# Input laid out with the model dimension along partitions; a 512-column projection first, token rows and constants asked for later, the recurrence's first steps later

**Trace summary.** The page is one execution under the profiler, slowest core; times in us unless marked ns, Lnnn a source line. Parts: engine busy times, 40 slices in busy tenths (PEclk is TensorE's granted clock), DMA queues, the critical chain, the costliest instruction groups (busy, mean ns, idle before and its releaser), DMA issues. The chain is left out here.

```text
span 2279.7 us, 21884 instructions
## 1 busy us (share of the span) xinstructions
PE 2057.9 (90%) x8173; PEld 1336.6 (59%) x8173; DVE 1292.2 (57%) x2032; ACT 814.4 (36%) x1772; POOL 275.5 (12%) x271
## 2 busy tenths in 40 slices
PE   8999999989988999967787898899787899999997
PEld 7888888844444444422333344444333898999886
DVE  6555565455555555546566555556645766575555
ACT  6455565222221222212222222122222565355553
POOL 0000000011121112122121111211213000000000
PEclk9999999999999999989999999999999999999999
DMA  7555556499999999999999999999999755466662
GB/s 246 155 168 165 164 197 241 151 425 428 428 428 427 427 428 427 427 427 415 426 410 428 427 428 427 427 424 428 414 428 407 234 167 166 133 204 197 187 199 75
DMA packets 90777, 729.90 MB, mean 320 GB/s; under 512 B 10512, under 2 KB 10768, under 8 KB 53680
## 3 DMA queue, kind: packets, MB, share of 16 engines
q0 software_dynamic: 37440, 536.89, 55.6%
q1 hardware_dynamic: 53232, 191.63, 25.9%
HBM read 724.28 MB, written 4.19 MB: 320 GB/s over the span
## 5 line engine op out<-in xcount | busy, mean ns | idle before, releaser
L1524 PE MATMUL bank<-ring,work 128*128 128x512 f32 x2032 | 962.1, 618 | 183.4 <-ACT work L1625 180.7
L1828 DVE CUSTOM_DVE_ANT_0 ring<-ring,mix_t 128x2048 f32<-128x2048 f32 x256 | 586.9, 2293 | 545.9 <-DMA ring<-in_peer_rows_dram,work 544.5
L1524 PEld LDWEIGHTS bank<-ring,work 128*128 128x128 f32 x2032 | 375.3, 194 | 691.6 <-issue 379.9
L490 DVE TENSOR_TENSOR ring_r<-ring,ring_r 128x1024 fp32r<-128x1024 f32 (+2 forms) x300 | 334.6, 1145 | 297.9 <-ACT ring_r L469 297.6
L1712 POOL DMA_INDIRECT ring<-in_peer_rows_dram,work x254 | 261.7, 1030 | 1482.0 <-PE bank L1524 942.6
L1617 ACT ACTIVATE work<-work 128x1 f32<-128x1 f32 x256 | 51.9, 203 | 943.6 <-DVE work L1828 943.5
L523 PE MATMUL bank<-ring_r,mix_r 128*128 128x512 f32 (+1 forms) x1152 | 364.3, 392 | 0.0
L469 ACT ACTIVATE ring_r<-ring 128x1024 fp32r<-128x1024 f32 (+2 forms) x300 | 289.2, 994 | 173.7 <-DMA ring<-in_w_out_dram 53.3
L523 PE MATMUL bank<-ring_r,act_r 128*128 128x512 f32 (+1 forms) x768 | 268.8, 384 | 0.0
L523 PEld LDWEIGHTS bank<-ring_r,mix_r 128*128 128x128 f32 x1152 | 214.7, 188 | 43.3 <-DVE ring_r L490 1.0
L520 PE MATMUL bank<-act_r,ring_r 128*128 128x256 f32 (+1 forms) x1136 | 215.7, 285 | 1.4 <-DVE mix_r L565 1.4
(11 more groups left out here) (411 smaller groups left out, 1267.5 us busy)
## 6 DMA issues: line engine op xcount, KB each, us to landing
ring<-in_w_in_dil_dram SPq DMA_DIRECT2D x72, 512.0 KB, 3.5
ring<-in_w_out_dram SPq DMA_DIRECT2D x64, 512.0 KB, 3.6
ring<-in_w_in_mo_dram SPq DMA_DIRECT2D x48, 384.0 KB, 3.5
h<-in_w_query_dram SPq DMA_DIRECT2D x15, 1024.0 KB, 11.3
ring<-in_w_in_gla_dram SPq DMA_DIRECT2D x24, 512.0 KB, 3.7
ring<-in_w_in_ml_oz_dram SPq DMA_DIRECT2D x24, 512.0 KB, 3.6
h<-in_xa_wkv_dram SPq DMA_DIRECT2D x8, 1024.0 KB, 22.2
ring<-in_w_in_lru_dram SPq DMA_DIRECT2D x16, 512.0 KB, 4.2
```

Source lines behind the costliest of these rows:

```text
L490: dve.tensor_tensor(low(c), raw(c), plain(high(c)), ALU.subtract).then_inc(k.weights_low, 1)
L1524: m = pe.matmul(B[c][:, :], diag[:, d % 2, :], slots[:, d % DEPTH, 1, c * 512:(c + 1) * 512], start=first, stop=last)
L1828: dve.tensor_tensor_reduce(row, row, xn[:, t, :], 1.0, 0.0, ALU.mult, ALU.add, dots[:, p, j:j + 1]) \
```

**Starting point.**

| | us |
|---|---|
| median of 3 runs | 2283.34 (2282.64 to 2284.58) |
| the profiled execution | 2281.52 |
| its span, first to last instruction | 2279.7 |
| PE busy | 2057.9 (90%) |
| DVE busy | 1292.2 (57%) |
| ACT busy | 814.4 (36%) |
| POOL busy | 275.5 (12%) |

**Computes.**

```python
def first_block(x, norm1_g, w_in, ...):
        xn = rms_norm(x, norm1_g[l])          # x * rsqrt(mean(x*x) + eps) * gain
        h = xn @ w_in[l]
        qa, ka, va, gdf, gdb, ra, qd, kd, vd = jnp.split(h, split_points, axis=-1)
        oa = gla_mixer(qa, ka, va, gdf, gdb, ra, ...)   # gated linear attention, 2 directions
        od = dilated_mixer(qd, kd, vd, ...)
        x = x + jnp.concatenate([oa, od], axis=-1) @ w_out[l]
        x = x + peer_ffn(rms_norm(x, norm2_g[l]), ...)  # gathers rows of 16384 experts
```

**Change tried.** The host also lays out x with the model dimension along partitions (`x_t`), and SP loads that in four pieces of 512 KB, interleaved with the first weight chunks. PE's 32 transposes are gone; ACT and DVE read `x_t` from SBUF. The token rows come later (2 MB in one DMA, asked for at tick 1.5) into a free part of `h`, where each engine squares 2048 columns in one instruction at tick 3. The other constants are asked for at tick 2. An early Copy on ACT brings the table load forward. The order of chunks is now: 0 and 1 of gla block 0, 2 and 3 the gates, 4 to 9 the rest of block 0. Chunks 0 to 3 wait for 2, 4, 8 and 16 low parts of x. The recurrence's steps up to the copies of q and k sit 0.5 to 1.5 ticks later.

```diff
@@ norm1_beside @@
+    x_t = shaped(k.x[:, :], KC, T)
+    rows_at = mem.h3[:, :, H_VD - D:H_VD]
+    TICKS = [-AHEAD + (b + 1) / PER_TICK for b in range(4)]
     def load(sp):
         yield -AHEAD
-        sp.dma_start(k.const[:, 0:FIRST_CONSTS], ins["consts"][:, 0:FIRST_CONSTS]).then_inc(ident_in, 16)
-        for b in range(4):
-            if b == 2:
-                yield TICKS[b]
-            sp.dma_start(k.x3[:, :, cols(b)], x_rows[:, :, cols(b)]).then_inc(x_in[b], 16)
-        yield -AHEAD + 4
+        sp.dma_start(k.const[:, 0:FIRST_CONSTS], ins["consts"][:, 0:FIRST_CONSTS]).then_inc(gain_in, 16)
+        for b, tick in enumerate(TICKS):
+            yield tick
+            sp.dma_start(x_t[:, part(b), :], ins["x_t"][:, part(b), :]).then_inc(x_in[b], 16)
+        yield 1.5
+        sp.dma_start(rows_at, ins["x"].rearrange("(t p) d -> p t d", p=P)).then_inc(rows_in, 16)
+        yield 2
         sp.dma_start(k.const[:, FIRST_CONSTS:], ins["consts"][:, FIRST_CONSTS:]).then_inc(const_in, 16)
-    def tensor(pe):
...
-                    m = pe.transpose(turn_at(kc)[:, t * P:(t + 1) * P], k.x3[:, t, kc * P:(kc + 1) * P], k.c("ident"))
+    def pool(gp):
+        yield -AHEAD
+        gp.memset(k.sums[:, 0:1], 0.0).then_inc(table_ready, 1)
     def scalar(act):
+        act.activation(k.sums[:, 1:2], k.sums[:, 0:1], ACT.Copy)
...
-                act.activation(x_hi[:, kc, :], turn_at(kc), ACT.Copy, scale=gain[:, kc:kc + 1]).then_inc(x_high, 1)
+                act.activation(x_hi[:, kc, :], x_t[:, kc, :], ACT.Copy, scale=gain[:, kc:kc + 1]).then_inc(x_high, 1)
+        yield 3
+        act.wait_ge(rows_in, 16)
+        act.activation(rows_at[:, 0, :], rows_at[:, 0, :], ACT.Square, accum_out=mem.ss1[:, 0:1]).then_inc(squared_act, 1)
         act.wait_ge(meaned, 1)
         act.activation(mem.sd1, mem.ms1, ACT.Sqrt).then_inc(rooted, 1)
-        yield 3
+        yield 4
         act.wait_ge(inverted, 1)
     def vector(dve):
...
+        yield 3
+        dve.wait_ge(rows_in, 16)
+        x = rows_at[:, 1, :]
+        dve.tensor_tensor_reduce(x, x, x, 1.0, 0.0, ALU.mult, ALU.add, mem.ss1[:, 1:2]).then_inc(squared_dve, 1)
+        dve.wait_ge(squared_act, 1)
+        dve.wait_ge(squared_dve, 1)
+        dve.tensor_scalar(mem.ms1, mem.ss1, 1.0 / D, EPS, ALU.mult, ALU.add).then_inc(meaned, 1)
+        yield 3.5
         dve.wait_ge(rooted, 1)
         dve.reciprocal(mem.rstd1, mem.sd1).then_inc(inverted, 1)
@@ gla_beside: the ticks of its first steps @@
PE:  logits 2 -> 3.5, sums 4 -> 5.5, tails 5 -> 6.5, turns 8 -> 9
ACT: Exp and Ln 2 -> 3.5, 4 -> 5.5, 5 -> 6.5, 6 -> 7, q copy 8 -> 9, k copy 9 -> 9.5
DVE: L929 to L932 2 -> 3.5, 4 -> 5.5, 5 -> 6.5, q 6 -> 7, k 7 -> 8
@@ first_block @@
-    order = [c for job in (gates, gla, dil) for c in job.in_order()] + out1.in_pairs()
+    order = gla.in_order()
+    order[2:2] = gates.in_order()
+    order += dil.in_order() + out1.in_pairs()
-    const_in = norm1_beside(k, mem, beside, stream)
+    const_in = norm1_beside(k, mem, beside, stream, ((0, 2), (1, 4), (2, KC // 2), (3, KC)))
@@ lay_out @@
+    a["x_t"] = np.ascontiguousarray(i["x"][0].T.reshape(KC, P, T).transpose(1, 0, 2))
```

More of the change, by code:

```diff
@@ L629, in __init__ @@
         self.top, self.den = area.take(DIL_H, NT), area.take(2, DIL_H, NT)
-        self.ms1, self.sd1, self.rstd1 = (area.take(NT) for _ in range(3))
+        self.ss1, self.ms1, self.sd1, self.rstd1 = (area.take(NT) for _ in range(4))
         area = Area(x[:, :])
@@ L656, in out_lo, with norm1_beside @@
         return self.act_r[:, at, :]
-def norm1_beside(k, mem, beside, stream, name="norm1"):
-    B, gain, ins = k.banks, k.c("norm1_g"), k.ins
+def norm1_beside(k, mem, beside, stream, need_at, name="norm1"):
+    gain, ins = k.c("norm1_g"), k.ins
     x_hi, x_lo = shaped(k.mix_r[:, :], KC, T), shaped(k.act_r[:, :], KC, T)
[L668 to L671, removed]
-    x_in = [k.sem(f"{name}_x_in{b}") for b in range(4)]
[L673 to L677, removed]
+    x_t = shaped(k.x[:, :], KC, T)
+    rows_at = mem.h3[:, :, H_VD - D:H_VD]
+    gain_in, const_in, rows_in, x_high, x_low, squared_act, squared_dve, meaned, rooted, inverted = (
+        k.sem(f"{name}_{n}") for n in ("gain_in", "const_in", "rows_in", "x_high", "x_low", "squared_act", "squared_dve",
+                                       "meaned", "rooted", "inverted"))
+    x_in = [k.sem(f"{name}_x_in{b}") for b in range(4)]
+    table_ready = k.sem(f"{name}_table_ready")
+    TICKS = [-AHEAD + (b + 1) / PER_TICK for b in range(4)]
+    part = lambda b: slice(4 * b, 4 * b + 4)
@@ L679, in load @@
     def load(sp):
         yield -AHEAD
-        sp.dma_start(k.const[:, 0:FIRST_CONSTS], ins["consts"][:, 0:FIRST_CONSTS]).then_inc(ident_in, 16)
-        for b in range(4):
-            if b == 2:
-                yield TICKS[b]
-            sp.dma_start(k.x3[:, :, cols(b)], x_rows[:, :, cols(b)]).then_inc(x_in[b], 16)
-        yield -AHEAD + 4
-        sp.dma_start(k.const[:, FIRST_CONSTS:], ins["consts"][:, FIRST_CONSTS:]).then_inc(const_in, 16)
-    def tensor(pe):
[L690 to L697, removed]
-                    m = pe.transpose(turn_at(kc)[:, t * P:(t + 1) * P], k.x3[:, t, kc * P:(kc + 1) * P], k.c("ident"))
-                if kc % 2:
-                    m.then_inc(x_turned, 1)
+        sp.dma_start(k.const[:, 0:FIRST_CONSTS], ins["consts"][:, 0:FIRST_CONSTS]).then_inc(gain_in, 16)
@@ L702, in scalar @@
     def scalar(act):
+        yield -AHEAD
+        act.wait_ge(table_ready, 1)
+        act.activation(k.sums[:, 1:2], k.sums[:, 0:1], ACT.Copy)
         for b, tick in enumerate(TICKS):
@@ L705, in scalar @@
             if b == 0:
-                act.wait_ge(ident_in, 16)
+                act.wait_ge(gain_in, 16)
+            act.wait_ge(x_in[b], 16)
             for kc in range(4 * b, 4 * b + 4):
-                act.wait_ge(x_turned, kc // 2 + 1)
-                act.activation(x_hi[:, kc, :], turn_at(kc), ACT.Copy, scale=gain[:, kc:kc + 1]).then_inc(x_high, 1)
[L710 to L714, removed]
+                act.activation(x_hi[:, kc, :], x_t[:, kc, :], ACT.Copy, scale=gain[:, kc:kc + 1]).then_inc(x_high, 1)
+        yield 3
+        act.wait_ge(rows_in, 16)
+        act.activation(rows_at[:, 0, :], rows_at[:, 0, :], ACT.Square, accum_out=mem.ss1[:, 0:1]).then_inc(squared_act, 1)
         act.wait_ge(meaned, 1)
         act.activation(mem.sd1, mem.ms1, ACT.Sqrt).then_inc(rooted, 1)
-        yield 3
+        yield 4
         act.wait_ge(inverted, 1)
@@ L722, in vector @@
             yield tick
+            if b == 0:
+                dve.wait_ge(gain_in, 16)
             for kc in range(4 * b, 4 * b + 4):
                 dve.wait_ge(x_high, kc // 2 * 2 + 2)
-                dve.scalar_tensor_tensor(x_lo[:, kc, :], turn_at(kc), gain[:, kc:kc + 1], x_hi[:, kc, :].bitcast(F32),
+                dve.scalar_tensor_tensor(x_lo[:, kc, :], x_t[:, kc, :], gain[:, kc:kc + 1], x_hi[:, kc, :].bitcast(F32),
                                          ALU.mult, ALU.subtract).then_inc(x_low, 1)
[L727 to L738, removed]
+        yield 3
[6 more added lines that the diff above has]
+        yield 3.5
         dve.wait_ge(rooted, 1)
@@ L743, in norm1_beside @@
     beside.load.append(load)
-    beside.tensor.append(tensor)
+    beside.pool.append(pool)
     beside.scalar.append(scalar)
     beside.vector.append(vector)
-    for n in range(2):
-        stream.chunks[n].needs = [(x_low, KC // 2 * (n + 1))]
+    for p, parts_in in need_at:
+        stream.chunks[p].needs = [(x_low, parts_in)]
     return const_in
@@ L790, in tensor @@
     def tensor(pe):
-        yield 2
+        yield 3.5
         pe.wait_ge(const_in, 16)
@@ L796, in tensor @@
             pe.matmul(B[4 + t][:, :], gd_t[:, t * P:(t + 1) * P], up, start=True, stop=True).then_inc(logits, 1)
-        yield 4
+        yield 5.5
         pe.wait_ge(la_ready, 1)
@@ L803, in tensor @@
             pe.matmul(B[6 + t][:, :], k.c("same"), la[:, t, :], start=True, stop=True).then_inc(tails, 1)
-        yield 5
+        yield 6.5
         pe.wait_ge(tails_out, 2)
@@ L811, in tensor @@
         m.then_inc(tails, 1)
-        yield 8
+        yield 9
         pe.wait_ge(q_done, 2)
@@ L893, in scalar @@
         act.activation(shaped(decay.rearrange("p a b c d -> p (a b c d)"), 16), B[6][:, 0:16], ACT.Exp).then_inc(dec_done, 1)
-        yield 6
+        yield 7
         act.wait_ge(summed, 1)
@@ L901, in scalar @@
             act.activation(q_t[:, d, :, :].rearrange("p a b -> p (a b)"), B[4 + d][:, :], ACT.Copy).then_inc(q_out, 1)
-        yield 9
+        yield 9.5
         for d in range(2):
@@ L948, in vector @@
                                      grow[:, :, d * 256:(d + 1) * 256], ALU.mult, ALU.mult).then_inc(q_done, 1)
-        yield 7
+        yield 8
         for d in range(2):
```

**Effect.** The edit hardly moved the run time (+0.3%).

The changed kernel took 2290.9 us (median), the kernel before 2283.64 us beside it. The ratio is 1.003, with a 95% interval from 1.0021 to 1.004: slower by 7.3 us, with 4.8 to 9.1 as its bounds. Its profiled span is 2288.4 us, against 2279.7.

What follows compares the result with a forecast made beforehand. PE bounds the kernel from 28 us on. Second halt's end 51.1, matmuls 2.06, sums 3.04 and L809 give 57.9 against 52.46, 5.4 us later; clock 1.0 makes 6.4: 2289.7 us, 8 in 10 within 2281.0 to 2293.5.

Steps and rivals of the forecast that it cites:

- Both halts: PE stands 4.7 us at L796 for the constants, then 7.3 us in chunk 10 for ACT's copy of bank 0.
- Landing: DMA queue: with token rows ahead, the constants land at 32.9 us and chunk 11 at 35.5.
- 0.9 us that I gave back: Landing: x arrives in 4 KB runs; 401 instead of 307 GB/s from 4 to 8 us returns 0.38 MB.
- chain on DVE and ACT: From S through squares, root, chunk 12's parts, norm, Exp, Ln, chunk 13's high part and half the copies: S + 14.5, 51.1.
- S: Time when ACT has chunk 11's high part: landing 35.5 plus 1.1, 36.6 us.
- over 3 us for the constants: Sign that the prediction is right: L796 waits over 3 us for the constants.
- The clock: PE runs at the lower clock after the second halt: between 0 and 3.4 us lost, 1.0 taken.
- milestone: Chunk 11's start on PE, 52.46 us before; its lead or lag should reach the kernel's end unchanged.
- A: Only the constants' halt, ACT at the copy in time: 1.9 us earlier, 2281.4 us; chance 0.13.
- B: No halt, constants there at 28.2 too: 6.7 us earlier, 2276.6 us; chance 0.07.
- C: The gain is kept and lost elsewhere, about zero: 2283 us; chance 0.06.
- D: The recurrence's later steps stop PE as well, at L820: some 4 us more, 2294 us; chance 0.06.

Runs made afterwards that it cites:

- short rows: Changed kernel with only columns 0 to 511 of the token rows loaded and squared, 1.57 MB less: 2284.46 us, kernel before 2283.41.
- swapped requests: Changed kernel with the two late requests exchanged, constants at tick 1.5 and token rows at tick 2: 2291.33 us, kernel before 2283.41.
- quicker head: Changed kernel with 18 idle matmuls ahead of chunk 0 on PE: 2290.7 us, kernel before 2283.91.
- filling the halts: Changed kernel with idle matmuls, 8 ahead of the wait for the constants and 22 ahead of that for bank 0: 2288.41 us, kernel before 2283.41.
- banks run: Changed kernel, but the gates' chunk no longer turns the banks, so block 1 gets banks 2 and 3: 2286.86 us, kernel before 2283.41.
- kept start: Changed kernel without token rows, squares of x_t on ACT, sums on DVE and PE, gates not turning banks, idle matmuls first, earlier recurrence steps: 2279.54 us, before 2283.18.

**Why the prediction was right, point by point.**

**The forecast** was 2289.7 us, with 8 in 10 between 2281.0 and 2293.5; measured are 2290.9.

**The sign and the mechanism** held. Both halts are where I put them, released by what I named, and the second is followed from chunk 11's landing to the copy as I followed it.

**Landing.** I said 35.5 for chunk 11; its high part began at 35.48. Constants: 32.9 said, 32.94 measured. That it fits to 0.1 us is in part luck. The 0.9 us that I gave back stood for 401 GB/s from 4 to 8 us; 354 were measured, which is worth 0.5 us, and most of the rest came from 407 instead of 401 GB/s behind it. The short rows show that these bytes are the cause, the swapped requests that their order isn't.

**The chain on DVE and ACT.** S was 36.6 said and 36.44 measured (L705's start); the copy began 13.5 us later, where I had 13.85, and PE went on 14.2 later, where I had 14.5. The table loads showed no drain: L872's load begins 0.02 us behind Exp's end at 46.72 (45.66 + 1.06), and Ln 0.01 us behind the load. The figure of the Trainium skill ("ScalarE: Activation LUTs", section "What ACT_TABLE_LOAD costs"), which would have given 2291, has to give way to the trace, though the time came out near it.

**The first halt** was 1.9 us and not 4.7, the second 5.1 and not 7.3. Of my signs, "over 3 us for the constants" failed. For the first halt the term that failed is PE's early work: chunk 0 started at 9.11 instead of 8.5 and ran at the low clock, 0.43 us a matmul where I had 0.229, so PE came at 31.0 and not at 28.2. For the second it is the clock behind the first halt: I had the gate logits and chunk 7 at full speed, they took 2.08 and 4.25 us instead of 1.91 and 2.75, and PE came to the bank at 45.6 and not at 43.8. The swapped requests show it from the other side: without the first wait PE was at the bank at 42.3. The lengths of the halts were wrong, their ends right (50.66 against 51.1), and only the ends count: the quicker head and the swapped requests show this. I had said so myself of the clock behind the first halt, that it would fall before the second and cost nothing.

**The clock** was mis-sized: 1.0 us taken, 2.2 measured (7.27 us from 50.66 to 57.93, against 2.06 + 3.04), and filling the halts gave back 2.3 by the times, 1.9 at the milestone. These 1.2 us more, less the 0.4 of landing and chain together (51.1 said, 50.66 measured), turn 6.4 into the 7.2 of the milestone: two errors of opposite sign, so the total is nearer than its terms.

**Rivals.** A and B would have needed weights to pass the bulk rows in the queue; they didn't. C is out by the time, slower with the whole interval above 1. D did not occur: PE has no further wait up to 200 us, so the slack that I counted on was there. The earlier start is real, but was not on the path: PE began 4.1 us earlier, and only a kernel without the rows and without the long halts came out ahead, by 3.6 us.

**What to carry to other kernels.**

Before an early start is bought, follow the chain that ends the stretch: here it ran through chunk 11's landing and four steps on ACT (squares, root, Exp, Ln), and the 2 MB of rows put ahead of it delayed it by 5 us while PE began 4 us earlier. Reordering work also turns whatever rotates (here PSUM banks), so list who frees each bank before and after. And let a reduction that needs only a sum use data that is there already, placed so that no engine waits for it.

**What the runs showed of the hardware that I had not expected.**

- **POOL and DVE stop each other.** A POOL tensor_tensor of 1024 columns (1.89 us where it isn't held up) stretches DVE's scalar_tensor_tensor beside it: 6.58 us for four instead of 1.67, and up to 10.69 beside POOL's additions, whether POOL reads x_t or something else. DVE's tensor_tensor is no exception: 2.91 us instead of 1.22 behind POOL, and when it was first, POOL took 2.90 instead of 1.89. The Trainium skill ("SBUF — State Buffer", section "SBUF: two separate sides") has the two share a port pair as an exclusive lock, for an operation of DVE with two SBUF inputs against one of POOL that reads SBUF, and whichever starts first holds it for its whole instruction; the runs agree.
- **Short halts can cost clock, and need not.** Before the change I had a wait of 4.63 us as my only row. Here 1.9 us (for the constants), 1.8 us and even 0.6 us of waiting with narrow products behind it were followed by matmuls at 0.43 us. But 1.17 us for la_ready in the banks run were not (the granted clock was 1.00 from 50.5 to 53.7 us), nor were the 0.56 us of the kernel before. What decides between them these runs don't show.
- **The head runs slow unseen.** The clock column shows 1.00 from 0 us on, but the first twelve matmuls stand about 0.43 us apart, as they do where the column shows 0.50. With idle matmuls ahead of them (the kept start) they stand 0.23 apart. Here only the matmuls' distances tell.
